# Third-branch tiles laid in turns: token-major values and their partner projections alternate, and the layer norm moves behind them

**Profile.** How to read it: one execution, slowest core, us unless ns; L and a number is a source line. 1 busy time by engine, 2 the same in 40 slices (tenths; PEclk the granted TensorE clock), 3 DMA queues, 4 the chain that set the end, 5 groups by cost and what they waited for, 6 DMA issues and landing times. The chain is left out here.

```text
span 1903.1 us, 26512 instructions
## 1 busy us (share of the span) xinstructions
PE 1889.8 (99%) x10600; PEld 1696.9 (89%) x10600; DVE 1241.8 (65%) x1617; ACT 850.4 (45%) x1190; POOL 96.9 (5%) x148
## 2 busy tenths in 40 slices
PE   8999999999999999999999999999999999999999
PEld 7888888888888899899888888888888888998998
DVE  7767746666566786377577677566665667863775
ACT  5544444444334464155335444444443344642554
POOL 0000001111111000000000000011111110000000
PEclk9999999999999999999999999999999999999999
DMA  5322347777787455366333222577777774653663
GB/s 203 94 75 71 86 114 206 193 195 197 200 213 208 125 177 174 100 191 197 122 100 95 68 78 80 143 191 194 207 199 197 210 195 128 189 160 104 201 211 123
DMA packets 85897, 295.68 MB, mean 155 GB/s; under 512 B 20368, under 2 KB 20624, under 8 KB 84624
## 3 DMA queue, kind: packets, MB, share of 16 engines
q1 hardware_dynamic: 73104, 218.49, 37.0%
q0 software_dynamic: 12672, 75.51, 17.5%
HBM read 291.79 MB, written 77.66 MB: 194 GB/s over the span
## 5 line engine op out<-in xcount | busy, mean ns | idle before, releaser
L1076 ACT ACTIVATE w_high<-raw 128x1024 fp32r<-128x1024 f32 x396 | 418.3, 1057 | 780.1 <-PE bank L851 651.0
L1284 DVE TENSOR_TENSOR w_low<-raw,w_high 128x1024 fp32r<-128x1024 f32 x396 | 483.0, 1222 | 142.8 <-ACT w_high L1076 136.1
L851 PE MATMUL bank<-h_high,w_high 128*128 128x512 f32 x1344 | 518.7, 386 | 9.0 <-DVE h_low L1289 8.2
L851 PE MATMUL bank<-h_low,w_high 128*128 128x512 f32 x1344 | 510.1, 380 | 0.0
L851 PE MATMUL bank<-h_high,w_low 128*128 128x512 f32 x1344 | 510.1, 380 | 0.0
L851 PEld LDWEIGHTS bank<-h_high,w_high 128*128 128x128 f32 x1344 | 254.7, 190 | 45.3 <-issue 8.2
L851 PEld LDWEIGHTS bank<-h_high,w_low 128*128 128x128 f32 x1344 | 254.5, 189 | 36.2
L851 PEld LDWEIGHTS bank<-h_low,w_high 128*128 128x128 f32 x1344 | 254.7, 189 | 35.1
L851 PE MATMUL bank<-in_high,w_high 128*128 128x512 f32 x672 | 255.4, 380 | 0.0
L851 PE MATMUL bank<-in_low,w_high 128*128 128x512 f32 x672 | 254.7, 379 | 0.0
L851 PE MATMUL bank<-in_high,w_low 128*128 128x512 f32 x672 | 254.7, 379 | 0.0
(11 more groups left out here) (166 smaller groups left out, 2451.7 us busy)
## 6 DMA issues: line engine op xcount, KB each, us to landing
raw<-weights SPq DMA_DIRECT2D x325, 512.0 KB, 4.2
weight_sums<-weights POOLq DMA_DIRECT2D x108, 512.0 KB, 6.5
raw<-weight_sums SPq DMA_DIRECT2D x72, 512.0 KB, 4.1
weight_sums<-weight_sums POOLq DMA_DIRECT2D x36, 512.0 KB, 4.0
turned<-rows SPq DMA_DIRECT2D x3, 768.0 KB, 7.4
xT<-x_t SPq DMA_DIRECT2D x8, 256.0 KB, 5.7
decay_sb<-decay SPq DMA_DIRECT2D x8, 256.0 KB, 4.0
out_t<-xT SPq DMA_DIRECT2D x8, 256.0 KB, 4.5
```

The source lines that it names most:

```text
L851: return pe.matmul(o, w, m, start=start, stop=stop)
L1076: act.activation(w_high[:, PART_SLOT[s], :, :], raw[:, s % RAW_SLOTS, :, :], ACT.Copy).then_inc(part_high_w.sem, 1)
L1284: dve.tensor_tensor(w_low[:, PART_SLOT[s], :, :], raw[:, s % RAW_SLOTS, :, :], w_high[:, PART_SLOT[s], :, :], ALU.subtract).then_inc(part_ ...
```

**Timings so far.**

| what | before |
|---|---|
| time, median of 3 runs | 1905.05 us (1904.66 to 1905.68) |
| the profiled execution's own time | 1904.88 us |
| its span | 1903.1 us |
| TensorE matmul busy | 1889.8 us, 99% |
| VectorE busy | 1241.8 us, 65% |
| ScalarE busy | 850.4 us, 45% |

**Task.**

```python
def spatial_gating(u, v, ln_g, ln_b, w_s, b_s):
    B, S, _ = v.shape
    nc = S // SG_CHUNK
    v = layer_norm(v, ln_g, ln_b)          # over the 512 features of each token
    vg = v.reshape(B, nc, SG_CHUNK, SG_GROUPS, SG_DIM)
    mask = jnp.tril(jnp.ones((SG_CHUNK, SG_CHUNK), dtype=bool))
    ws = jnp.where(mask[None], w_s, jnp.zeros_like(w_s))
    mixed = jnp.einsum('gnm,bcmgd->bcngd', ws, vg) + b_s.T[None, None, :, :, None]
    return u * mixed.reshape(B, S, SG_W)

for l in range(DEPTH):                     # 2 layers, 512 tokens, 1024 features, float32
    h = rms_norm(x, g_mix[l])
    qa, ka, va, ga, ub, vb, qc, kc, vc, gates = split_cols(h @ w_in[l])
    ya = ...                               # retention
    yb = spatial_gating(gelu(ub), gelu(vb), sg_ln_g[l], sg_ln_b[l], sg_w[l], sg_b[l])
    yc = ...                               # dilated attention
    merged = (gt[:, :, 0] * (ya @ w_branch[l, 0]) + gt[:, :, 1] * (yb @ w_branch[l, 1])
              + gt[:, :, 2] * (yc @ w_branch[l, 2]))     # gt = sigmoid(gates)
    x = x + merged @ w_o[l]
    h = rms_norm(x, g_ffn[l])
    gate, up = jnp.split(h @ w_gate_up[l], 2, axis=-1)
    x = x + (silu(gate) * up) @ w_down[l]
```

**Patch.** The eight tiles `sv` 0 to 3 and `su` 0 to 3 are laid as `sv 0, su 0, sv 1, su 1, ...`. The statistics of the norm stand behind the last `su` tile, and its four blocks behind the four tiles after that, which are gate 0, gate 1, proj 0 and proj 1 of branch 0; before, that was one `su` tile earlier for each of the other three and the first gate. TensorE's wait for a free bank is now found from the last ordinary tile that used the same bank. Instructions on the data are the same in kind and number.

```diff
     for h in range(HEADS):
         t += [("rq", h), ("rk", h), ("rg", h)] + gated(2, [h])
-    t += [("sv", c) for c in range(HEADS)] + [("su", c) for c in range(HEADS)]
+    for c in range(HEADS):
+        t += [("sv", c), ("su", c)]
     t += gated(0) + gated(1)
...
     t = AT["sv", 0]
-    post[t + 4] += [("lnvar",)]
+    post[AT["su", HEADS - 1]] += [("lnvar",)]
     for b in range(BLK):
-        post[t + 5 + b] += [("ln", b)]
+        post[AT["su", HEADS - 1] + 1 + b] += [("ln", b)]
...
                 elif i == AT["rk", 0]:
                     pe.wait_ge(values_ready.sem, values_ready.at(base, "rv", 2))
-                elif i >= 2 * AHEAD_OF_NORM and first == 0:
-                    wait_evacuated(pe, base, i - (4 if i < 3 * AHEAD_OF_NORM else
-                                                  2 + HEADS if i in (AT["su", 0], AT["su", 1]) else 2))
+                elif first == 0:
+                    same = [u for u in range(i) if TILES[u][0] not in TOKEN_ROLES and bank_of(base, u) is bank_of(base, i)]
+                    if same:
+                        wait_evacuated(pe, base, same[-1])
```

**After the run.** The edit hardly moved the run time (+0.21%).

The changed kernel takes 1909.36 us (median of 18 runs, 1908.54 to 1910.12) where the kernel before takes 1905.41 us (18 runs beside it, 1904.66 to 1906.71): 3.95 us more, a ratio of 1.0021 with a 95% interval of 1.0014 to 1.0028. The profiled execution took 1909.2 us, its span is 1907.4 us. TensorE had 10,600 matmuls and VectorE 1617 instructions in both kernels; ScalarE has 1188 instead of 1190, two table loads (`ACT_TABLE_LOAD`) fewer. The norm's statistics and each of its four blocks now stand three tiles later in the list: behind su 3, gate 0, gate 1, proj 0 and proj 1, where it was su 0, 1, 2, 3 and gate 0.

The account below looks back on a forecast made before the run. The prediction took TensorE to bound the kernel, with VectorE made late by the moved norm. Waits of about 1.0 and 1.2 us, 2.2 in each of two layers, 4.4 in all, took 1905.1 us to 1909.4, range 1905.6 to 1911.6.

Parts of the forecast that it names:

- The order can win nothing: Around the norm TensorE starts a matmul every 0.22 us without a gap, so reordering tiles can win nothing there.
- VectorE placed end to end by its old durations: From the last su tile's end (458.1 us), VectorE work laid in sequence: proj 0's bank free at 474.2, block 3 at 480.6.
- Two waits, 1.0 and 1.2 us, 4.4 us in all: TensorE waits at gate 2 for proj 0's bank and at the first mix for block 3: 2.2 us in each layer.
- the first term: Gate 2 wants proj 0's bank, free at 474.2 us, when proj 1 ends at about 473.6: about 1.0 us of waiting.
- the new start: TensorE's restart after waiting for proj 0's bank, counted within the about 1.0 us of waiting at gate 2.
- slower by over 0.2%: Outcome for the whole kernel's time, given a chance of 0.60, against 0.34 for within 0.2% and 0.06 for faster.
- Three of the four slots that follow are tighter: Of four slots now taking norm work, three are tighter: proj tiles last 2.6 us and need two 0.69 us VectorE operations.
- The statistics: Norm statistics, 2.47 + 0.38 us with a mask product of about 0.69, counted among the VectorE work that moves.
- The sv and su stretch gets lighter on VectorE and stays full on TensorE: In the sv and su tiles VectorE has less work after the change, while TensorE stays full; no size given.
- The way to end not slower: VectorE runs about a microsecond less late than placed, bank and norm arrive as TensorE asks, time stays at 1905.1 us.

**Why the prediction was right, and where its size was off.**

The main cause, outright: the norm's four blocks now stand behind gate 0, gate 1, proj 0 and proj 1 of branch 0, three tiles later than before, and there VectorE is late for TensorE twice a layer. TensorE waits for the bank of proj 0 (0.78 us lost) and for norm block 3 ahead of the first mix (1.15 us lost), 1.93 us a layer and 3.9 in two, of 3.95 measured. Undoing only the tile order left the cost as it was (1909.55 us). Moving only the norm did away with it: one tile earlier, the wait for the bank alone was left (1906.76 us); with nothing of it behind gate 1, all the cost was gone with the tiles in turns (1905.55 us, against 1905.53 for the kernel before).

The two losses add up, but they are not two independent prices. VectorE had no idle time from 469.82 to 483.6 us, so block 3 would have been done at the same moment had the bank been free in time. The first mix started at 480.71 us; by the trace of before (478.63, and 0.20 us for the later start of this trace) it was due at 478.83, 1.9 us sooner. An estimate from these rows, which no run tested: without the wait for the bank, TensorE would have waited that much longer for block 3, and the time would have been the same.

- "The order can win nothing": right. TensorE started a matmul every 0.22 us all through the stretch before, 24 in a tile of 5.18 us, and the kernel with the tiles in turns and the norm out of the way took the time of before. The Trainium skill, page "TensorE: Matmul & The Clock Gate", section "Back-to-back issue gap", gives 512/2.4 + 2.5, about 216 ns, for the gap of an isolated matmul of 512 columns. 5.18/24 is 0.216 us, so the long stream here keeps that gap. The same section has about 131 ns for a sustained stream; that is not what this stream shows, and the measurement decides.
- "VectorE placed end to end by its old durations": right, and this carried the forecast. The first-layer trace of after runs 0.20 us late from the start of the program on (the reciprocal of the first norm stands at 24.05 us against 23.85). With that taken off, the statistics gave way to gate 0's read-out at 464.0 (predicted 464.0), block 0 gave way to gate 1's read-out at 468.7 (468.7), block 1 to proj 0's at 472.7 (472.8), proj 0's bank came free at 474.1 (474.2), block 3 was done at 480.4 (480.6).
- "Two waits, 1.0 and 1.2 us, 4.4 us in all": the mechanism was right and the sum 0.45 us too large. They measured 0.78 and 1.15 us, 3.9 us in all. In the first term the bank was 0.6 us late as placed, but 0.4 us was charged for the new start, and that measured 0.16: TensorE starts 0.06 us after the bank comes free, and the next matmul 0.32 us after it instead of 0.22. This error hardly reaches the sum, since what the first wait doesn't take the second does. The sum hangs on block 3: placed at 480.6 against a mix due by 478.5 (479.5 less the 1.0 of waiting), it was done at 480.4 against a mix due at 478.6, which is 1.7 us late, and 0.2 went to the new starts.
- That 1909.4 us was forecast and 1909.36 measured is closer than the sum was, and luck: the forecast added 4.4 us to 1905.05, the median of three runs, while the 18 runs beside the changed kernel have 1905.41. The chance of 0.60 for "slower by over 0.2%" fell on a measured 0.21%, with an interval of 0.14 to 0.28: that it is slower is clear, that it is by over 0.2% isn't.
- Why a proj tile is the tight place: the Trainium skill, page "Perfetto Trace Analysis", section "Matmuls", advises rotating independent matmul groups through different PSUM banks, so that the read-out of one overlaps the next group's matmuls. The trace agrees, for two banks: the overlap lasts as long as the tile in the other bank, and that is 2.6 us for a proj tile.
- "Three of the four slots that follow are tighter": wrong as a sentence. Of gate 0, gate 1, proj 0 and proj 1, the two gates are tiles of 5.18 us as the su tiles were; only the two proj tiles are short (2.6 us). The placing itself used the right lengths.
- The statistics were named among the moved work without saying that they cost nothing. With them alone put ahead of the last su tile the kernel still took 1909.33 us, since VectorE had almost caught up by gate 1 in either case.
- "The sv and su stretch gets lighter on VectorE and stays full on TensorE": right. From 436 to 456 us VectorE was busy 12.9 of 20 us before and 6.3 after, and TensorE had its 48 matmuls per 10 us in both. The lighter stretch was worth nothing, as no wait had been there to remove.
- The way to end not slower, VectorE a microsecond less late so that bank and norm arrive in time, didn't come about, as VectorE kept to its durations. It was also worked out wrong. A microsecond would have freed the bank in time, but block 3 was 1.9 us late for a mix that nothing else held up, so by these rows about 0.9 us a layer would have stayed (an estimate). Not slower asked for VectorE to be about 2 us less late.

**What to carry to other kernels.**

When one engine is full and waits for nothing in a stretch, moving another engine's work there can win nothing, and whether it costs is read from when that other engine keeps each appointment, not from its busy share or from the amount of work moved. A bank that is full at 471.3 us, read out in 1.4 us and wanted again at 473.7 bears about 0.9 us of delay: here block 1, 1.9 us of work right ahead of that read-out, put it off by 1.6 us, which cost 0.78; with nothing ahead of it and two blocks right behind it nothing was lost. So place the moved work end to end by the durations that the trace has, and put it where the tile that runs meanwhile is a full one, or behind the read-out that is awaited. A full tile ahead doesn't help: gate 1 is one, and the block behind it ran into proj 0. Where an engine is late twice in one chain, look at the last appointment first: by the estimate above, mending the first alone would have won nothing, while with the last one mended only 0.78 us a layer was left.

**What the runs showed of the hardware.**

A chain of 27 rows of VectorE could be placed ahead of time from single rows to within 0.25 us over 22 us. Neither another order of the tiles nor other traffic beside them changed the durations: in the first layer's stretch the cut took 1.21 to 1.23 us and a product of two 128x512 operands 0.66 to 0.69 in all six traces. Nor did it matter to TensorE that four token banks were open while ordinary tiles were added up in a fifth: it had its 48 matmuls per 10 us from 436 to 456 us, as before. The Trainium skill, page "Perfetto Trace Analysis", section "Identifying the Most-Contended Engine", says that matmul busy time is no good measure of how near TensorE is to its limit. The trace agrees: the page of the profile has it 1889.8 us busy before and 1890.9 after, although 3.9 us were lost, and the loss is read from the starts of single matmuls, 1.93 us a layer.
